# Order of the work around V's second half: three gate units between its tiles, the attention directly behind it

## The diff under test

After it the step list runs V(1,0), QT, unit 10, V(1,1), unit 11, V(1,2), unit 12, V(1,3), then CS and PS 0, then unit 13 with PS 1, SC, SZ, the first gate's sigmoid, YT, PT 0, YN and PS 2 behind it, and the second gate's units 14 to 17 among the rest. The sample part of the first gate accumulates in PSUM bank 5, the prompt part of the second gate in bank 1.

```diff
@@ -92,7 +92,7 @@
 
 
 
-ACCS = [("glu_b", [(5, 1)]), ("glu_a", [(0, 1)]), ("q", [(5, 1), (5, 1)]), ("gate0", [(0, 1), (1, 1)]), ("gate1", [(5, 1), (1, 1)])]
+ACCS = [("glu_b", [(5, 1)]), ("glu_a", [(0, 1)]), ("q", [(5, 1), (5, 1)]), ("gate0", [(0, 1), (5, 1)]), ("gate1", [(1, 1), (5, 1)])]
 ACCS += [("conv0", [(0, 1), (0, 1)]), ("att0", [(5, 1), (5, 1)]), ("conv1", [(0, 1), (0, 1)]), ("att1", [(5, 1), (5, 1)])]
 ACCS += [("o", [(0, 1), (1, 1)])] + [(f"f{i}", [(5, 0), (6, 0)] if i % 2 == 0 else [(2, 0), (7, 0)]) for i in range(NF)]
 ACCS += [("y", [(0, 1), (1, 1)])]
@@ -123,16 +123,15 @@
     st += [("UE",), ("W", 7), ("V", 0, 0), ("UT",)]
     st += [("CV", n) for n in range(2 * KC)]
     st += [("V", 0, 1), ("NP", U_Q), ("NS", U_Q), ("VSE",), ("V", 0, 2), ("NP", U_Q + 1), ("NS", U_Q + 1), ("QE",), ("V", 0, 3), ("V", 1, 0), ("QT",)]
-    st += [("V", 1, t) for t in range(1, 4)] + [("VE",)]
+    for t in range(3):
+        st += [("NP", U_G + t), ("NS", U_G + t), ("V", 1, t + 1)]
+    st += [("VE",), ("CS",), ("PS", 0)]
     after = {
-        10: [("CS",), ("PS", 0)],
-        11: [("PS", 1), ("SC",), ("SZ",)],
-        12: [("YT",), ("PT", 0), ("YN",), ("PS", 2)],
-        13: [("GE", 0), ("PT", 1), ("PS", 3)],
-        14: [("YB",), ("PO", 0), ("PT", 2)],
-        15: [("YL",), ("PO", 1), ("PT", 3)],
-        16: [("AT",), ("PO", 2), ("PO", 3), ("POE",), ("SF",)] + [("PV", i) for i in range(PAGES)] + [("PN",)],
-        17: [("GE", 1), ("SO",)],
+        13: [("PS", 1), ("SC",), ("SZ",), ("GE", 0), ("YT",), ("PT", 0), ("YN",), ("PS", 2)],
+        14: [("YB",), ("PO", 0), ("PT", 1), ("PS", 3)],
+        15: [("YL",), ("PO", 1), ("PT", 2)],
+        16: [("PO", 2), ("PT", 3), ("AT",)],
+        17: [("PO", 3), ("POE",), ("SF",)] + [("PV", i) for i in range(PAGES)] + [("PN",), ("GE", 1), ("SO",)],
         18: [("M1", 0)],
         19: [("M2", 0)],
         20: [("M1", 1), ("MT", 0)],
@@ -143,7 +142,7 @@
         after.setdefault(last, []).append(("FE", i))
         after.setdefault(last + 1, []).insert(0, ("FT", i))
     whole = lambda u0, u1: [x for u in range(u0, u1) for x in [("NP", u), ("NS", u)] + after.get(u, [])]
-    st += whole(U_G, U_WO)
+    st += whole(U_G + 3, U_WO)
 
     o, f, y = U_WO, U_FI, len(UNITS) - 3
     st += [("NP", o), ("MT", 1), ("NP", o + 1), ("NP", o + 2), ("NP", o + 3), ("NS", o), ("OE", 0), ("NS", o + 1), ("NS", o + 2), ("XT", 0), ("NS", o + 3)]
@@ -711,7 +710,7 @@
                     if u == U_Q:
                         pe.wait_ge(s.own_ready, 1)
                         pe.wait_ge(s.zeroed, 4)
-                    elif u == U_G:
+                    elif u == U_G + 4:
                         pe.wait_ge(s.v_read, 1)
                     elif m == "conv":
                         pe.wait_ge(s.conv_ready, 1)
```

## What the kernel has to compute

```python
proj = h @ w_in                                   # h = RMSNorm(x); glu | q | k | v | gate_conv | gate_att
u = glu[..., :CONV_CH] * sigmoid(glu[..., CONV_CH:])
conv_d = silu(layer_norm(causal_depthwise_conv(u))) @ w_conv_out
z = (q . k) * HEAD_DIM ** -0.5 + bias             # per head; the keys of the sample come from a paged cache too
a = where(mask, exp(log_sigmoid(z) - (rev - c)), 0)   # stick-breaking: c = softplus(z), rev = its reverse cumsum
att_d = (a @ v) @ w_att_out
merged = sigmoid(gate_conv) * conv_d + sigmoid(gate_att) * att_d
x = x + rms_norm(merged @ w_o)
x = x + rms_norm(swiglu(rms_norm(x) @ w_ffn_in) @ w_ffn_out)
```

## Baseline

| what | value |
|---|---|
| time before, median of 3 runs | 244.07 us (243.63 to 244.24) |
| the profiled execution's own time | 244.57 us |
| its span on the slowest core, core 1 | 242.5 us |
| spans of cores 0 to 3 | 241.1, 242.5, 238.7, 241.9 us |
| spans of cores 4 to 7 | 234.1, 235.6, 234.8, 236.7 us |
| mean granted TensorE clock, cores 0 to 3 | 0.989, 0.985, 1.000, 0.989 |
| granted clock of core 1 from 84.0 to 92.6 us, and from 92.6 to 97.0 us | 0.75, 0.71 |
| PE busy (core 1) | 232.9 us, 96% |
| DVE, ACT, POOL busy (core 1) | 87.5, 73.7, 21.5 us |
| share of PE in the chain that ended last | 91% |
| last load of weights issued at (core 1) | 205.8 us |

### Profiler output for the unedited kernel

One profiled execution on the slowest core, in us unless ns is written; L12 is line 12 of the kernel. 1 busy time (PEld: TensorE's weight loads), 2 busy tenths in 40 slices (PEclk: granted clock), 3 DMA queues, 4 the chain that ended last, 5 costly groups with the idle time before them and its releaser, 6 DMA issues.

```text
span 242.5 us, 5735 instructions; the slowest of 8 cores (234.1 to 242.5 us)
## 1 busy us (share of the span) xinstructions
PE 232.9 (96%) x2581; PEld 134.9 (56%) x2581; DVE 87.5 (36%) x121; ACT 73.7 (30%) x154; POOL 21.5 (9%) x27
## 2 busy tenths in 40 slices
PE   8999999999999959999998999999999999999993
PEld 8989986777686325445365443444434345534431
DVE  0779489989970046270112123200100101100003
ACT  3796599320142113851020313410210101220011
POOL 1000000058701730000000000000000000000000
PEclk9999999999999976999999999999999999999999
DMA  7899999999999999999999959999999999999201
GB/s 190 249 304 339 331 330 334 319 326 196 316 295 350 322 337 329 323 347 312 322 311 336 324 178 296 305 316 323 330 342 316 349 332 347 322 337 337 101 0 65
DMA packets 13775, 71.15 MB, mean 293 GB/s; under 512 B 2804, under 2 KB 3828, under 8 KB 6456
## 3 DMA queue, kind: packets, MB, share of 16 engines
q1 hardware_dynamic: 12328, 66.52, 85.0%
q0 software_dynamic: 1280, 4.20, 5.1%
q10 hardware_dynamic: 144, 0.08, 0.2%
HBM read 69.86 MB, written 0.93 MB: 292 GB/s over the span
## 4 chain that ended last, share of the span: by engine, by line
PE 91%; DMA 3%; issue 2%; ACT 1%; DVE 1%; SPq 0%
PE ps L580 38%; PE ps L606 19%; PE ps L698 9%; PE ps L544 7%; PE ps L671 5%; PE ps L555 4%; DMA xw<-x_w 3%; PE ps L809 2%; PE ps L786 2%; PE ps L797 1%; PE ps L686 1%; PE ps L613 1%; PE ps L832 1%; ACT hH L908 1%; PE ps L635 0%
## 5 line engine op out<-in xcount | busy, mean ns | idle before, releaser
L580 PE MATMUL ps<-w_raw,hfT 128*32 128x512 f32 (+1 forms) x384 | 42.0, 559 | 0.0
L1260 DVE SCALAR_TENSOR_TENSOR hid<-ps,small,silu_f 64x256 f32<-64x256 f32 (+2 forms) x12 | 6.7, 589 | 48.7 <-PE ps L606 29.5
L606 PE MATMUL ps<-w_raw,hfT 128*32 128x256 f32 (+1 forms) x384 | 22.5, 361 | 0.0
L580 PE MATMUL ps<-w_raw,hq 128*32 128x512 f32 (+1 forms) x192 | 21.0, 550 | 0.0
L580 PE MATMUL ps<-w_raw,aT 128*32 128x512 f32 x176 | 20.5, 593 | 0.0
L580 PEld LDWEIGHTS ps<-w_raw,hfT 128*32 128x32 f32 x384 | 11.7, 110 | 15.9 <-issue 12.1
L606 PEld LDWEIGHTS ps<-w_raw,hfT 128*32 128x32 f32 x384 | 12.2, 110 | 14.5 <-issue 10.2
L1050 ACT ACTIVATE silu_f<-ps,small 64x256 f32<-64x256 f32 (+2 forms) x12 | 6.6, 548 | 31.4 <-PE ps L580 27.8
L1070 DVE TENSOR_TENSOR w_lo<-w_raw,w_hi 128x2048 fp32r<-128x2048 f32 x6 | 13.7, 2289 | 1.8 <-ACT w_hi L860 1.7
L1274 POOL DMA_INDIRECT keys<-cache_k,idx x8 | 12.4, 1545 | 2.1 <-issue 2.1
L606 PE MATMUL ps<-w_raw,hq 128*32 128x256 f32 (+1 forms) x192 | 11.8, 344 | 0.5 <-issue 0.5
(11 more groups left out here) (177 smaller groups left out, 333.7 us busy)
## 6 DMA issues: line engine op xcount, KB each, us to landing
w_raw<-w_units SPq DMA_DIRECT2D x57, 1024.0 KB, 17.1
xw<-x_w SPq DMA_DIRECT2D x8, 514.0 KB, 10.3
g_o<-g_post SPq DMA_DIRECT2D x1, 384.0 KB, 9.0
xo<-x_own SPq DMA_DIRECT2D x1, 384.0 KB, 10.0
g_y<-g_post SPq DMA_DIRECT2D x1, 384.0 KB, 14.4
u_out<-uT SPq DMA_DIRECT2D x1, 256.0 KB
y_out<-yy SPq DMA_DIRECT2D x1, 256.0 KB
consts<-consts SPq DMA_DIRECT2D x1, 218.0 KB, 14.5
```

Source lines behind the costliest of these rows:

```text
L580: last = pe.matmul(ps[TILE * j:TILE * j + TILE, b, 0:n], rows_[:, k, TILE * (j % 2):TILE * (j % 2) + TILE], w, start=(first and i == 0), s ...
L606: last = pe.matmul(out, rows_[:, k, TQ:ROW], w, start=(first and i == 0 and b != b_p), stop=(done and i == len(ks) - 1), skip_group_check= ...
L1260: dve.scalar_tensor_tensor(out=hid[TQ:P, i % 2, cols], in0=bank[TQ:P, 0:cols.stop - cols.start], scalar=r_2[TQ:P, n:n + 1], in1=silu_f[TQ: ...
```

## A guess before measuring

The prediction took TensorE to bound the kernel, at 91% of the chain of waits. It summed -5 us from gaps and clock loss and +3.5 us from new stalls to -1.5 us: 242.6 us, range 239.5 to 247.0.

## On the chip

Run time went up by 2.8%.

The changed kernel is slower. The ratio of its time to that of the kernel before is 1.028, with a 95% interval of 1.022 to 1.034. The median of the kernel before was 244.16 us beside them.

A forecast was written before the change was run, and what follows sets the result against it.

The forecast's parts named there:

- The step on the gaps: Sample's scores on core 1: running SC two units later, behind sparser instruction streams, removes most gaps and clock loss, -5 us.
- The strongest way to the other side: Gaps come from something accompanying the values' page loads, starting with V's end; they stay, new stalls add up: 247 us.
- The step on the new stalls: TensorE waits 1.9 us at YB, 0.6 us at PO 0 and about 1 us at SO: together +3.5 us.
- The step on the weights' queue: Near 85 us the queue may run dry for a moment, but leads TensorE by many units later: counted as nothing.

## Review

### Why the prediction was wrong

The prediction was 242.6 us, 1.5 us faster, in a range up to 247.0 us; measured was a ratio of 1.028, 248.99 us in the profiled execution. It summed a gain of 5 us, from gaps of TensorE in the sample's scores that were to go, and a cost of 3.5 us, from new stalls of TensorE.

**The main cause.** The change leaves too little of TensorE's own work between dependent steps of the attention, and TensorE, which bounds the kernel, stands still three times: 1.70 us before the transposes of the normalised convolution rows, 0.58 us before the first pair's output, 0.91 us before the transposes of the sample's output. After these stalls the granted clock falls. On core 4, a core without other gaps, that adds 1.5 us between the first stall and the next gate unit (4.6 us, against 3.1 us on core 7 of the same execution, which had the same two waits and kept its clock) and 1.4 us in the prompt's part of the first unit behind the third stall (3.34 against 1.93 us). The values' second half, now spread between three gate units, accounts for about 0.5 us: from the first to the last tile's start core 4 took 35.4 us instead of 26.8, and three units of 2.7 us were put in between. Together this makes 6.6 us. Core 4's span grew by 8.1 us; 0.8 us of the rest was lost before the values' first tile, and 0.7 us is not assigned. With the value pages' gathers left out of both kernels, so that no other gaps disturb, the change cost 6.5 us on one die and 6.6 us on the other. And with only two steps moved, the gate's sigmoids ahead of the second pair's scores and the sample's output into the first unit of the projections, the second die's median came back from 240.7 to 236.3 us (234.3 us for the kernel before beside it).

**The step on the gaps** (5 us of gain, since the scores move two units later) failed outright. The prediction tied the gaps to the density of instructions at the scores. With the gathers of the value pages left out of the kernel before, the first die fell from 240.2 to 234.0 us and the gaps vanished. With the values' tiles put back together the gaps came back to 84 us while the scores stayed at their later place. So the gaps follow the start of those gathers by some 5 to 8 us, and the gathers start when the values' last tile is done. On core 3 the change moved the first gather from 78.6 to 87.6 us and the start of the gaps from 85.8 to 94.2 us, and it gained next to nothing: the gathers cost the first die 5.4 us after the change (245.9 against 240.5 us without them) and 6 us before it. The size of what could be gained, about 6 us, was right; moving the scores did not gain it. The prediction also held the pages' transfers to have landed. For the keys' pages that is so (on core 1 the last was issued at 65.0 us and none took over 15.1 us), but the value pages were issued from 77.9 to 86.4 us and took 11.4 to 17.0 us to land, so they were under way during the gaps from 84.9 to 89.6 us. The strongest way to the other side, that the gaps go along with the page loads and the new stalls add up, is what happened; it had been given a time of 247 us, without the clock, and no more than a part of the 0.38 for slower.

**The step on the new stalls** (1.9, 0.6 and about 1 us, together 3.5) was right in kind and size: 3.2 us measured. What was left out of it is what follows a stall, the clock: 2.9 us on core 4, nearly as much again. The profile before had a warning, a granted clock of 0.71 behind the gaps of core 1, and the prediction used it only for the gain. This miss alone would have turned the sign: a gain of 5 us and the measured cost of 6.6 us make the kernel 1.6 us slower. The Trainium skill, in "TensorE: Matmul & The Clock Gate", section "What's actually happening", says of the clock that "the default state is throttled, and activity releases the throttle". The trace agrees in so far as core 4 had 1.00 from 116 to 120 us and 0.57 from 120 to 124 us, behind the third stall. The fall does not follow from the stall alone: with the same wait of 1.70 us cores 4, 5 and 6 had 0.66 to 0.69 from 98 to 103 us, and core 7 kept 1.00. What decides it is open.

**The step on the weights' queue** (may run dry near 85 us, counted as nothing) holds as far as the runs show. The queue did run dry: on core 3 the DMA engines were busy for 0.08 of the time from 86 to 90 us. But with the values' tiles put back together, which starts the loads some 9 us earlier again, the second die took 239.9 us instead of 240.7 us, so this was worth less than 1 us there.

**The table load.** The Trainium skill, in "ScalarE: Activation LUTs", section "What ACT_TABLE_LOAD costs", gives about 1283 ns for the load and about 1380 ns of drain beside it, 2.66 us in all. The load of 1.28 us agrees; of the drain the trace shows nothing here, as the next activation starts at 95.74 us behind a load that ran from 94.45 us. One table load lies in the chain before the transposes of the convolution rows. By the page's 2.66 us for it the stall there would be an estimated 1.70 + 1.38 = 3.1 us; it was 1.70 us.

### What to carry to other kernels

Filling work of the engine that bounds a kernel is worth most between dependent steps of the other engines; before moving it elsewhere, write down for each dependent step how long its producers need and how much of the bounding engine's work is left beside them. A stall of TensorE of one or two microseconds can cost as much again through the clock behind it (here 3.2 us of stalls and 2.9 us of clock). And a gap without a named cause should be tied to something, by leaving that something out, before a gain is booked from moving it.

### What the runs showed of the hardware

Gathers of 2.1 MB issued from GpSimd went along with gaps of TensorE on all four cores of the first die, for some 4 to 5 us, beginning about 7 us after the first of them was issued (77.9 and 84.9 us on core 1 before the change), while no core of the second die showed them; without the gathers they were gone. ScalarE also got scores late there: on core 0 of the changed kernel it began on the sample's scores at 98.19 us, 4.5 us after the last of their matmuls by the profile. Without the gathers both dies took 234.0 us, so 2.1 MB out of 71 MB cost the slowest core about 6 us. Not every gather does this: the eight of the cached keys, as many bytes, issued from 51.6 to 69.5 us on the first die before the change, left no gap over 0.35 us there. How the gathers reach TensorE (the fetching of its instructions, semaphores, or memory load on that die) was not settled: no run separates these.

The clock fell behind a stall of only 0.91 us on all eight cores of the changed kernel (0.57 to 0.67 in a stretch of 4 us behind it), and moving the one step that caused it kept it at 1.00 there on all eight. The same stall does not always bring it: with only the gate's sigmoids moved, cores 3 and 7 had the 0.91 us too and kept 1.00.
